# Expert token rows: gathered by selection products, or fetched by row number from DRAM

### Which function is being tuned?

```python
def swiglu(h, w1, w3, w2):
    return (jax.nn.silu(h @ w1) * (h @ w3)) @ w2

def moe(h, router, w1, w3, w2):
    logits = (h @ router).astype(jnp.float32)
    top_val, top_idx = lax.top_k(logits, TOP_K)
    top_w = jax.nn.softmax(top_val, axis=-1)
    gate = jnp.sum(jax.nn.one_hot(top_idx, N_EXPERTS, dtype=jnp.float32) * top_w[..., None], axis=-2)
    gate = gate.astype(h.dtype)
    out = jnp.zeros_like(h)
    for e in range(N_EXPERTS):
        out = out + gate[..., e:e + 1] * swiglu(h, w1[e], w3[e], w2[e])
    return out

def reference(x, ...):
    for i in range(DEPTH):
        x = x + mixer(x, ...)
        hn = rmsnorm(x, ffn_norm[i])
        j = i // 2
        if i % 2 == 0:
            x = x + swiglu(hn, dense_w1[j], dense_w3[j], dense_w2[j])
        else:
            x = x + moe(hn, moe_router[j], moe_w1[j], moe_w3[j], moe_w2[j])
    return rmsnorm(x, final_norm)
```

### Which lines change?

The token rows are no longer split. ScalarE copies them as they are to rows_out, and GpSimd writes them to a DRAM tensor. The first item's rows are gathered from rows_out by 16 products in full float32. For each later item, TensorE finds slot token and gate with two small products after block 0 (find), VectorE copies them out (spots, take_pairs), GpSimd fetches the rows by an indirect DMA, and TensorE transposes them (8 transposes) before block 9. The transposed selection is compared directly by VectorE (place). The slots of VectorE and ScalarE for the new rows move to j = 9, and VectorE's split of the next item's block 0 is made in two halves, at j = 9 and j = 10. The constants, semaphores and small tiles for this, which the cut below leaves out, are token numbers beside the gates (pair_of), and one semaphore for each new step.

```diff
@@ -192,15 +193,17 @@
         blo = sb("blo", [P, BSPLIT, BIG], F32R, over=split_room, skip=4 * BSPLIT * BIG)
         assert places["q"][0] + 4 * BRAW * BIG <= places["g"][0]
         braw = sb("braw", [P, BRAW, BIG], F32, over=across("q", 4 * BRAW * BIG))
-        hth = sb("hth", [P, TT, D], F32R, over="g")
-        htl = sb("htl", [P, TT, D], F32R, over="g", skip=4 * TT * D)
+        rows_out = sb("rows_out", [P, TT, D], F32, over="g")
+        rows_in = sb("rows_in", [P, D], F32, over="g", skip=4 * TT * D)
+        tokens_at = sb("tokens_at", [P, 1], mybir.dt.int32)
+        toks = nc.dram_tensor("toks", (T, D), F32, kind="Internal").ap()
         xgh = sb("xgh", [P, KC, P], F32R, over="mga")
         xgl = sb("xgl", [P, KC, P], F32R, over="mga", skip=4 * KC * P)
         ysh = sb("ysh", [P, D], F32R, over="cv")
         ysl = sb("ysl", [P, D], F32R, over="cv", skip=4 * D)
         act3 = sb("act3", [P, 3 * P], F32, over="up")
         inner = sb("inner", [P, 3 * P], F32, over="up", skip=12 * P)
-        sel = sb("sel", [P, TT, P], F32R, over="up", skip=24 * P)
+        sel = sb("sel", [P, TT, P], F32, over="up", skip=24 * P)
         selt = sb("selt", [P, T], F32R, over="up", skip=32 * P)
         ith = sb("ith", [P, 2, 3, P], F32R, over="up", skip=40 * P)
         assert base[0] <= nc.sbuf_usable_end, base[0]
@@ -376,6 +383,22 @@
             nc.gpsimd.memset(ysh[:, :].bitcast(F32), 0.0).then_inc(yh_done, 2)
             nc.gpsimd.memset(ysl[:, :].bitcast(F32), 0.0).then_inc(yl_done, 2)
             nc.gpsimd.memset(selt[:, :].bitcast(F32), 0.0).then_inc(st_done, 1)
+
+            def fetch(i):
+                pool.wait_ge(next_done, i + 1)
+                pool.wait_ge(gath_done, i)
+                pool.sem_inc(fetch_due, 1)
+                nc.gpsimd.indirect_dma_start(rows_in[:, :], None, toks[:, :],
+                                             bass.IndirectOffsetOnAxis(tokens_at[:, 0:1], 0)).then_inc(row_in, 16)
+
+            for b in range(4):
+                t, at = b % 2, slice((b // 2) * 512, (b // 2) * 512 + 512)
+                pool.wait_ge(row_done, b + 1)
+                nc.gpsimd.dma_start(toks[t * P:(t + 1) * P, at], rows_out[:, t, at]).then_inc(row_out, 16)
+            pool.wait_ge(row_out, 4 * 16)
+            n = n_items(pool)
+            with pool.Fori(0, n, 1) as i:
+                fetch(i + 1)
 
 
         @block.scalar
@@ -594,12 +617,13 @@
 
                 for b in range(4):
                     act.wait_ge(tok_tr, b // 2 + 1)
-                    nc.scalar.copy(hth[:, b % 2, (b // 2) * 512:(b // 2) * 512 + 512], TOK[b][:, :]).then_inc(tokh_done, 1)
+                    nc.scalar.copy(rows_out[:, b % 2, (b // 2) * 512:(b // 2) * 512 + 512],
+                                   TOK[b][:, :]).then_inc(row_done, 1)
 
             def rows(i):
 
                 act.wait_ge(gath_done, i + 1)
-                nc.scalar.copy(slot_gate, pb[2][:, 0:1])
+                act.wait_ge(unit_done, i * NB + (UNITS - 2))
                 for b in range(2):
                     nc.scalar.copy(xgh[:, 4 * b:4 * b + 4, :], pb[b][:, :]).then_inc(xgh_done, 1)
 
@@ -638,15 +662,12 @@
                             w = GROUPS[gr]
                             act.wait_ge(trh_done, i * 4 + (gr + 1))
                             nc.scalar.copy(ith[:, gr % 2, 0:w, :], pb[3][:, 0:w * P]).then_inc(fh_done, 1)
+                        if j == 9:
+                            rows(i + 1)
                         if j == NB - 1:
                             outputs(i + 1)
                         else:
                             split_block(i, j + BSPLIT)
-                        if j == 10:
-                            rows(i + 1)
-                        if j == 1:
-                            act.wait_ge(str_done, i + 1)
-                            nc.scalar.copy(selt[:, :], pb[3][:, 0:T]).then_inc(st_done, 1)
 
             start()
             mixer(0)
@@ -967,18 +988,14 @@
                     if d == F - 1:
                         split_lo(DOWN0 + d + 4)
 
-            def split_block(i, j):
+            def split_block(i, j, part=None):
                 dve.wait_ge(hi_done, i * NB + (UNITS + j + 1))
                 w = cols(j % NB)
-                nc.vector.tensor_tensor(blo[:, j % BSPLIT, 0:w], braw[:, j % BRAW, 0:w],
-                                        bhi[:, j % BSPLIT, 0:w].bitcast(F32), ALU.subtract).then_inc(lo_done, 1)
-
-            def tokens():
-                for b in range(4):
-                    dve.wait_ge(tokh_done, b + 1)
-                    at = slice((b // 2) * 512, (b // 2) * 512 + 512)
-                    nc.vector.tensor_tensor(htl[:, b % 2, at], TOK[b][:, :], hth[:, b % 2, at].bitcast(F32),
-                                            ALU.subtract).then_inc(tokl_done, 1)
+                at = slice(0, w) if part is None else slice(part * (w // 2), (part + 1) * (w // 2))
+                ins = nc.vector.tensor_tensor(blo[:, j % BSPLIT, at], braw[:, j % BRAW, at],
+                                              bhi[:, j % BSPLIT, at].bitcast(F32), ALU.subtract)
+                if part != 0:
+                    ins.then_inc(lo_done, 1)
 
             def route():
 
@@ -1013,7 +1030,6 @@
                          t == TT - 1)
                 then(nc.vector.tensor_tensor(chose, one, two, ALU.add))
                 assert step[0] == CHOSE_AT
-                tokens()
                 dve.wait_ge(ex_done, 1)
                 e = small[:, 80:80 + TT]
                 then(nc.vector.tensor_scalar(small[:, 82:84], e, 1.0, None, ALU.add), True)
@@ -1040,6 +1056,8 @@
                     then(nc.vector.tensor_scalar(slot_of[:, 0:NEXP, t], lg[:, 8 * t:8 * t + 8], -1.0, None, ALU.add),
                          t == TT - 1)
                 pick(0)
+                spots(0)
+                take_pairs(0)
 
                 then(nc.vector.tensor_tensor_scan(rank, over, over, 0.0, ALU.add, ALU.max), True)
                 pf = small[:, 240:244]
@@ -1066,6 +1084,24 @@
                         slot_of[:, bass.ds(i, 1), t:t + 1].rearrange("p i t -> p (i t)")
                     nc.vector.tensor_scalar(sel[:, t, :], slot_no, where, None, ALU.is_equal).then_inc(chosen, 1)
 
+            def spots(i):
+
+                dve.wait_ge(found, i + 1)
+                dve.wait_ge(pair_done, i)
+                nc.vector.tensor_copy(tokens_at[:, :], pb[2][:, 1:2])
+                nc.vector.tensor_copy(next_pair, pb[2][:, 0:2]).then_inc(next_done, 1)
+
+            def take_pairs(i):
+                dve.wait_ge(next_done, i + 1)
+                dve.wait_ge(f32_done, i * 4 + FF)
+                dve.wait_ge(st_done, i + 1)
+                nc.vector.tensor_copy(small[:, 176:178], next_pair).then_inc(pair_done, 1)
+
+            def place(i):
+
+                dve.wait_ge(pair_done, i + 1)
+                nc.vector.tensor_scalar(selt[:, :], token_no, slot_token, None, ALU.is_equal).then_inc(st_done, 1)
+
             def rows(i):
                 for b in range(2):
                     dve.wait_ge(xgh_done, i * 2 + (b + 1))
@@ -1103,10 +1139,18 @@
                             w = GROUPS[gr] * P
                             dve.wait_ge(unit_done, i * NB + (UNITS + j + 1))
                             dve.wait_ge(fs_done, i * 4 + (FF + gr + 1))
+                            if gr == 0:
+                                dve.wait_ge(pair_done, i + 1)
                             nc.vector.scalar_tensor_tensor(out=inner[:, 0:w], in0=act3[:, 0:w], scalar=slot_gate,
                                                            in1=H3[:, 0:w], op0=ALU.mult, op1=ALU.mult).then_inc(f32_done, 1)
+                        if j == 0:
+                            pick(i + 1)
                         if j == 1:
                             accumulate(i, x_acc)
+                            place(i)
+                        if j == 9:
+                            take_pairs(i + 1)
+                            rows(i + 1)
                         if j in TURN_AFTER:
                             gr = TURN_AFTER.index(j)
                             w = GROUPS[gr]
@@ -1115,15 +1159,16 @@
                                                     pb[3][:, 0:w * P].rearrange("p (c s) -> p c s", c=w),
                                                     ith[:, gr % 2, 0:w, :].bitcast(F32), ALU.subtract).then_inc(fl_done, 1)
                         if j == 9:
-                            dve.wait_ge(str_done, i + 1)
-                            pick(i + 1)
-                        if j == 10:
-                            rows(i + 1)
-                        if j == NB - 1:
+                            split_block(i, NB, part=0)
+                        elif j == 10:
+                            split_block(i, NB, part=1)
+                        elif j == 11:
                             outputs(i + 1)
-                            split_block(i, NB + BSPLIT - 2)
-                        elif j < NB - 2:
```

(74 more changed lines are left out.)

### What did one profiled run look like?

One profiled execution on the slowest core, in us unless ns is written; L12 is line 12 of the kernel. 1 busy time (PEld: TensorE's weight loads), 2 busy tenths in 40 slices (PEclk: granted clock), 3 DMA queues, 4 the chain that ended last, 5 costly groups with the idle time before them and its releaser, 6 DMA issues.

```text
span 1371.3 us, 25320 instructions
## 1 busy us (share of the span) xinstructions
PE 1349.7 (98%) x9782; PEld 1305.4 (95%) x9782; DVE 1126.9 (82%) x1527; ACT 754.4 (55%) x837; POOL 3.4 (0%) x10
## 2 busy tenths in 40 slices
PE   8999999999999999999999999989999999999997
PEld 8998999999999999999899999989999999999996
DVE  5999988887676655699999798758888889789796
ACT  6634445564554444553444557436666666667664
POOL 0000000000000000000000000000000000000000
PEclk9999999999999999999999999989999999999998
DMA  6666544555565555466644455636888888888870
GB/s 256 200 188 188 163 140 148 173 167 190 154 200 185 184 181 184 142 197 189 199 140 148 144 185 169 211 160 249 345 316 316 334 323 327 320 337 329 336 278 31
DMA packets 57106, 295.67 MB, mean 216 GB/s; under 512 B 6336, under 2 KB 6464, under 8 KB 44608
## 3 DMA queue, kind: packets, MB, share of 16 engines
q1 hardware_dynamic: 57024, 294.51, 62.2%
HBM read 293.44 MB, written 1.05 MB: 215 GB/s over the span
## 4 chain that ended last, share of the span: by engine, by line
PE 95%; DVE 2%; ACT 1%; DMA 0%; issue 0%; SPq 0%; DVEq 0%; ACTq 0%
PE pa L1152 14%; PE pa L1156 14%; PE pa L1153 14%; PE pa L1475 9%; PE pa L1281 6%; PE pa L1457 6%; PE pa L1458 6%; PE pa L1461 6%; PE pb L1156 2%; PE pb L1152 2%; PE pb L1153 2%; PE pb L1431 1%; PE pb L1432 1%; PE pb L1304 1%; PE pb L1291 1%; PE pb L1503 1%
## 5 line engine op out<-in xcount | busy, mean ns | idle before, releaser
L390 ACT CAST whi<-raw 128x1024 fp32r<-128x1024 f32 x290 | 302.6, 1047 | 309.1 <-PE pa L1156 223.8
L669 DVE TENSOR_TENSOR wlo<-raw,whi 128x1024 fp32r<-128x1024 f32 x290 | 354.7, 1224 | 101.1 <-ACT whi L390 98.3
L973 DVE TENSOR_TENSOR blo<-braw,bhi 128x3072 fp32r<-128x3072 f32 (+1 forms) x98 | 301.3, 3093 | 38.4 <-ACT bhi L591 38.1
L591 ACT CAST bhi<-braw 128x3072 fp32r<-128x3072 f32 (+1 forms) x98 | 251.0, 2563 | 33.2 <-PE pa L1461 33.2
L681 DVE SCALAR_TENSOR_TENSOR cv<-up,con,cv 128x256 f32<-128x256 f32 x480 | 201.2, 482 | 0.0
L1152 PE MATMUL pa<-hnh,whi 128*128 128x256 f32 x768 | 189.9, 285 | 0.0
L1153 PE MATMUL pa<-hnl,whi 128*128 128x256 f32 x768 | 188.3, 283 | 0.0
L1457 PE MATMUL pa<-bhi,xgh 128*128 128x384 f32 (+1 forms) x512 | 163.6, 329 | 2.2 <-DVE xgl L1072 2.2
L1458 PE MATMUL pa<-bhi,xgl 128*128 128x384 f32 (+1 forms) x512 | 160.9, 324 | 0.0
L1153 PEld LDWEIGHTS pa<-hnl,whi 128*128 128x128 f32 x768 | 147.3, 192 | 0.0
L1152 PEld LDWEIGHTS pa<-hnh,whi 128*128 128x128 f32 x768 | 147.3, 192 | 0.0
(11 more groups left out here) (234 smaller groups left out, 2386.2 us busy)
## 6 DMA issues: line engine op xcount, KB each, us to landing
raw<-wts SPq DMA_DIRECT2D x290, 512.0 KB, 3.6
braw<-big SPq DMA_DIRECT2D x72, 1536.0 KB, 7.5
braw<-last_group SPq DMA_DIRECT2D x24, 1024.0 KB, 4.9
con<-consts SPq DMA_DIRECT2D x1, 1752.0 KB, 11.7
x<-xt SPq DMA_DIRECT2D x4, 256.0 KB, 5.8
out<-yout SPq DMA_DIRECT2D x4, 256.0 KB, 2.3
con<-consts SPq DMA_DIRECT2D x1, 137.5 KB, 2.2
```

What stands on the lines that cost most here:

```text
L390: nc.scalar.copy(whi[:, u % RING, :], raw[:, u % RING, :]).then_inc(hi_done, 1)
L591: nc.scalar.copy(bhi[:, j % BSPLIT, 0:w], braw[:, j % BRAW, 0:w]).then_inc(hi_done, 1)
L669: nc.vector.tensor_tensor(wlo[:, u % RING, :], raw[:, u % RING, :], whi[:, u % RING, :].bitcast(F32), ALU.subtract).then_inc(lo_done, 1)
L973: nc.vector.tensor_tensor(blo[:, j % BSPLIT, 0:w], braw[:, j % BRAW, 0:w], bhi[:, j % BSPLIT, 0:w].bitcast(F32), ALU.subtract).then_inc(lo ...
```

### What were the times without the change?

| what | before |
|---|---|
| time, median of 3 | 1373.08 us |
| the profiled execution's own time | 1373.14 us |
| its span in the profile | 1371.3 us |
| TensorE busy, of the span | 98% |
| VectorE busy | 82% |
| ScalarE busy | 55% |
| granted TensorE clock, mean | 0.991 of full |
| one item in the middle of the loop (1140.5 to 1193.8) | 53.3 us |
| in it: TensorE, VectorE, ScalarE busy | 53.30, 45.75, 35.91 us |
| in it: DMA share, rate | 0.85, 325 GB/s |
| from 900.0 to 925.7, around the routing: TensorE busy, granted clock | 21.89 us, 0.80 |

### What happened to the run time?

Slower: a run takes 3.6% more time than it did.

The changed kernel takes 1422.52 us (median of 4 runs, 1422.03 to 1423.95) against 1373.09 us. The ratio is 1.0364, with a 95% interval of 1.0346 to 1.0382: 49.4 us slower.

What follows compares the result with a forecast made beforehand. TensorE was taken as the bound, busy through the whole 53.3 us item: 53.3 - 2.9 + 2.2 + 1.7 = 54.3, about +8 us in eight. With +3.7 ahead of the loop about 1385; with clock loss 1388 us, range 1373 to 1403.

Steps and rivals of the forecast that it cites:

- the cost given to find: Expert loop, TensorE: find costs 0.39 us an item, as much as the gate products cost.
- The clock: TensorE's clock: new gaps may cost some more, taking the sum from about 1385 to 1388 us.
- The wait in scatter: Scatter's third part waits for spots, which VectorE reaches after three splits: 2.2 us of idle TensorE an item.
- The gap ahead of the last block: Block 11 stands right behind the last transposes, the gather no longer hiding the way to itl: 1.7 us idle an item.
- The work saved: TensorE per item: gather 3.53 and sel transposes 0.22 us leave, eight transposes 0.87 and find 0.39 come; net 2.88 us.
- Ahead of the loop: Before the loop spots(0) stands before the plan, whose chain now follows the gather instead of running beside it: +3.7 us.
- The first gather: Ahead of the loop: the 16 full-precision products should take as long as the 32 they replace.

### Why the kernel got slower, and why the forecast fell short

The forecast was slower, 1388 us with a range up to 1403; the chip took 1422.5.

**Main cause, shown.** TensorE waits in find for VectorE's comparison (pick), which writes the selection sel that find reads. The step of the prediction that failed is the cost given to find: it charged find 0.39 us of products and no wait, and put its first wait in scatter. It even added VectorE's time for pick to that later wait, but did not ask who else waits for pick. In VectorE's order pick stands behind two splits, 6.6 us, and these behind the end of the item before; TensorE has done block 0 after some 4.3 us and idles. In the trace find waited 29.7 us in all, 0.7 in the first item and 4.1 in each of the other seven. With the comparison alone moved to the end of the item before, the kernel took 1388.0 us in place of 1422.5: 34.5 of the 49.4 us lost.

**The clock, mis-sized.** The prediction let new gaps cost "some more", about 3 us in the whole kernel. They cost 3.0 us an item, about 21 us in seven. Over seven items the mean rose from 53.3 to 59.6 us. TensorE's own work at full clock fell by 2.6, and the two waits are 4.1 and 1.8; that gives 56.6, and leaves 3.0 us an item. TensorE's busy time says the same: 52.5 and 55.1 us in two items of the changed kernel with a granted clock of 0.97 and 0.92, 50.6 for the same products at 1.00. Of the 3.0, 1.9 belong to the wait in find: block 1's products behind it took 0.53 us in place of 0.33 for some 4 us, in all seven items. With TensorE kept busy through that wait by products that nobody reads, block 1 ran at full clock and an item took 57.9 us. The rest is 2.6 us more in each of three items, those in which products behind the gap ahead of the last block ran at the lower level too (0.63 us in place of 0.39). The same gap of 1.84 us left the clock at its full level in the other four, and no run shows what decides it. These are the two levels, 2.4 and 1.2 GHz, that the Trainium skill describes in "TensorE: Matmul & The Clock Gate", section "What's actually happening": the low level is the default and activity releases it. The trace agrees as far as it goes: the level fell after TensorE had idled and came back while it worked.

**The sum.** Over the whole kernel about 21 us of work saved stand against 29.7 us of waits in find, 14.7 ahead of the last block, about 21 of clock and 3.8 ahead of the loop: 48 of the 48.9 us by which the span grew.

**The wait in scatter: right in mechanism, hidden in the result.** 2.2 us an item were forecast for scatter to wait for spots, VectorE's copy of the row numbers behind the third split. In the changed kernel it waited 0.3 us in all, in the first item, because in the others TensorE had already lost 4.1 us at find. With the comparison moved it appeared, 1.6 us each, and moving spots ahead of the third split took it away: 1388.0 became 1377.5 us. The forecast read one line of the trace wrongly, without effect on its sum: 1204.25 is the end of the transposes of sel behind the scatter, and the scatter itself ended before them, near 1204.0.

**The kernel that was forecast.** With the comparison moved the kernel took 1388.0 us and an item 54.4, where the forecast for the changed kernel said 1388 and 54.3. So the prediction describes a kernel in which pick is early. That the two times agree to the microsecond is in part luck: less work was saved and a shorter wait in scatter found than forecast, and the 3 us set aside for the clock were not needed in its seven items.

**The gap ahead of the last block: right.** 1.7 us of idle TensorE were forecast once the gather no longer covers the way from the last transposes over ScalarE and VectorE to itl, the operand of the last block; 1.84 measured.

**The work saved: near.** 2.88 us an item were forecast. With both early waits gone and the 1.85 us gap left, an item at full clock took 52.5 us, and TensorE was busy for 50.6 of them against 53.3 before: 2.6 us saved.

**Ahead of the loop: right.** 3.7 us were forecast for the plan's chain standing behind the first find. From the first router product to the first block it was 20.1 us before (905.6 to 925.7) and 23.9 after (903.8 to 927.7), 3.8 more, and TensorE's wait for the first rows grew by as much, from 2.25 to 6.05 us. The first gather, 16 full-precision products in place of 32, took 3.8 us (917.35 to 921.13) against 3.7 (919.21 to 922.92), as forecast.

**The fetch: no part in it.** It landed about 25 us before its use, and two kernels that kept it whole recovered 34.5 us (comparison moved) and 45.0 us (comparison and spots moved).

What stays open: how the two half splits and the first gather in full precision would count alone; neither was tried. No variant that was run beats the kernel before: the best, with comparison and spots moved and the new rows' transposes put back ahead of the last block, took 1375.1 us against 1373.0.

### What carries over to other kernels?

For every new instruction on the engine that sets the time, list all semaphores it waits for, and find each one's producer in the producer's own order: a half-microsecond comparison behind 6.6 us of other work cost 4.1 us of wait an item, and 1.9 more in clock. A step that can be done early should be issued where its engine is idle, as VectorE was just ahead of ysl, some 9 us sooner. A large operation taken off the critical engine may also have been a cover: removing 3.5 us of gather uncovered 1.8 us of latency behind it.

### What did the runs show of the hardware that was not expected?

Gaps of 1.84 or 1.85 us on TensorE were followed by the lower clock in some items and not in others of the same run: with comparison and spots moved, 54.04 us at 0.97 and 52.47 us at 1.00 for the same work. More idle time did not mean a lower clock: with the comparison alone moved, each item had that gap and a wait of 1.6 us in scatter, and all seven stood at 1.00.

Sixteen products (32 records, 3.73 us) in a wait kept the clock and took the later items from 59.6 to 57.9 us, though nobody reads what they compute.

Issuing the indirect DMA held GpSimd for 0.94 us in the changed kernel, and the rows landed after 8.8 us (median). With comparison and spots moved it held GpSimd for 3.2 us in seven of eight items, and the rows landed after 12.2 us. There a split of VectorE ran over the issue (the split from 1205.69 for 3.35 us, the issue from 1206.63), in the changed kernel none did. That the split is the cause was not tried alone; in neither kernel did TensorE wait for the rows.
